# Hyena convolution: the butterflies on the spectral products moved from GpSimd to VectorE

### What is the reference?

```python
def bidir_long_conv(u, h_fwd, h_bwd, d):
    L = u.shape[1]
    k = jnp.concatenate([h_fwd, jnp.zeros_like(h_fwd[:1]), jnp.flip(h_bwd[1:], axis=0)], axis=0)
    y = jnp.fft.irfft(jnp.fft.rfft(u, n=2 * L, axis=1) * jnp.fft.rfft(k, axis=0)[None], n=2 * L, axis=1)[:, :L]
    return y + u * d

def hyena(v, gates, filt, d):
    z = v
    for o in range(HYENA_ORDER):
        z = gates[o] * bidir_long_conv(z, filt[:, o, 0], filt[:, o, 1], d[o].astype(F32))
    return z
```

### What was edited?

GpSimd has no work left in the convolution stage. The four to six operations that it did on each pair's products are now issued by VectorE, directly behind the sum `R[..., 0, :]` in `dve_first_part`. In each pair the even part (`ge`) now comes ahead of the odd part (`GA`). Semaphores, buffers and operations are otherwise the same.

```diff
@@ dve_first_part
                 dve.wait_ge(s.av, n + 1)
                 dve.tensor_tensor(s.R[n % 2][:, :, 0, :], s.pa[:, :, 0, :], s.pa[:, :, 1, :], ALU.add).then_inc(s.qv, 1)
+                s.butterfly(dve, n)
@@
-            def pool(s, pool):
-                for r in range(4):
-                    GA, GC, GB = s.GA[r % 2], s.GC[r % 2], s.GB[r % 2]
-                    if r >= 2:
-                        pool.wait_ge(s.yf, 5 * (r - 1))
-                    for i, t in enumerate(s.PAIRS):
-                        n = 4 * r + i
-                        R, B = s.R[n % 2], s.pb[n % 2]
-                        pool.wait_ge(s.bv, n + 1)
-                        if n >= 2:
-                            pool.wait_ge(s.gev, n - 1)
-                        pool.tensor_tensor(R[:, :, 1, :], B[:, :, 0, :], B[:, :, 1, :], ALU.subtract).then_inc(s.pq, 1)
-                        pool.wait_ge(s.qv, n + 1)
-                        pool.wait_ge(s.pq, n + 1)
-                        pool.tensor_tensor(GA[:, t], R[:, 0], R[:, 1], ALU.subtract).then_inc(s.ga, 1)
-                        if i % 2 == 0 and n:
-                            pool.wait_ge(s.g4, n)
-                        pool.tensor_tensor(s.ge[i % 2], R[:, 0], R[:, 1], ALU.add).then_inc(s.gev, 1)
-                        if i % 2:
-                            pool.wait_ge(s.gev, n + 1)
-                            pool.tensor_tensor(GC[:, i // 2], s.ge[0], s.ge[1], ALU.add).then_inc(s.g4, 1)
-                            pool.tensor_tensor(GB[:, i // 2], s.ge[0], s.ge[1], ALU.subtract).then_inc(s.g4, 1)
+            def butterfly(s, dve, n):
+                r, i = divmod(n, 4)
+                t, GA, GC, GB = s.PAIRS[i], s.GA[r % 2], s.GC[r % 2], s.GB[r % 2]
+                R, B = s.R[n % 2], s.pb[n % 2]
+                if r >= 2 and i == 0:
+                    dve.wait_ge(s.yf, 5 * (r - 1))
+                dve.wait_ge(s.bv, n + 1)
+                dve.tensor_tensor(R[:, :, 1, :], B[:, :, 0, :], B[:, :, 1, :], ALU.subtract).then_inc(s.pq, 1)
+                dve.wait_ge(s.qv, n + 1)
+                dve.wait_ge(s.pq, n + 1)
+                if i % 2 == 0 and n:
+                    dve.wait_ge(s.g4, n)
+                dve.tensor_tensor(s.ge[i % 2], R[:, 0], R[:, 1], ALU.add).then_inc(s.gev, 1)
+                dve.tensor_tensor(GA[:, t], R[:, 0], R[:, 1], ALU.subtract).then_inc(s.ga, 1)
+                if i % 2:
+                    dve.wait_ge(s.gev, n + 1)
+                    dve.tensor_tensor(GC[:, i // 2], s.ge[0], s.ge[1], ALU.add).then_inc(s.g4, 1)
+                    dve.tensor_tensor(GB[:, i // 2], s.ge[0], s.ge[1], ALU.subtract).then_inc(s.g4, 1)
@@ the list of stages in which GpSimd has work
-            run_block(nc, stages, stage_end, (Tail, Experts, MoeEnd, Retention, HyenaSplit), act_seq, dve_seq)
+            run_block(nc, stages, stage_end, (Tail, Experts, MoeEnd, Retention), act_seq, dve_seq)
```

### Where does the old version spend its time?

The page is one execution under the profiler, slowest core; times in us unless marked ns, Lnnn a source line. Parts: engine busy times, 40 slices in busy tenths (PEclk is TensorE's granted clock), DMA queues, the critical chain, the costliest instruction groups (busy, mean ns, idle before and its releaser), DMA issues. The chain is left out here.

```text
span 4238.6 us, 60813 instructions
## 1 busy us (share of the span) xinstructions
PE 4041.6 (95%) x26396; PEld 3549.0 (84%) x26396; DVE 1316.4 (31%) x3032; ACT 678.8 (16%) x1677; POOL 397.4 (9%) x363
## 2 busy tenths in 40 slices
PE   8999999989799999999998999999969999999996
PEld 4777786574499999999997888886459999999995
DVE  6434453575702121210004525334640000000003
ACT  0122221103210101111014111111411101111111
POOL 0000000253400000000004000000330000000002
PEclk9999999999899999999999999999979999999998
DMA  8400001224488888877773010103247777777775
GB/s 327 168 31 28 18 24 53 74 80 149 170 294 301 310 295 314 294 275 274 278 256 129 30 35 16 48 18 120 95 160 277 275 279 277 274 282 270 285 278 210
DMA packets 146852, 781.16 MB, mean 184 GB/s; under 512 B 14808, under 2 KB 51320, under 8 KB 100506
## 3 DMA queue, kind: packets, MB, share of 16 engines
q1 hardware_dynamic: 137370, 743.71, 47.1%
q0 software_dynamic: 9216, 33.56, 3.8%
HBM read 721.03 MB, written 56.20 MB: 183 GB/s over the span
## 5 line engine op out<-in xcount | busy, mean ns | idle before, releaser
L2329 PE MATMUL PS<-arena 128*128 128x144 f32 x11264 | 1440.9, 286 | 1.5 <-ACT arena L764 1.5
L2329 PEld LDWEIGHTS PS<-arena 128*128 128x128 f32 x11264 | 1406.3, 190 | 2.3 <-ACT arena L764 2.3
L2310 PE MATMUL PS<-arena 128*128 128x144 f32 x5632 | 742.7, 286 | 0.0
L2310 PEld LDWEIGHTS PS<-arena 128*128 128x128 f32 x5632 | 711.5, 190 | 1.6 <-DVE arena L2436 1.6
L2436 DVE TENSOR_TENSOR arena<-PS,arena 128x144 f32<-128x144 f32 x352 | 108.2, 307 | 1891.9 <-ACT arena L2401 1891.9
L2401 ACT ACTIVATE arena<-PS 128x144 f32<-128x144 f32 x352 | 102.1, 290 | 1697.9 <-PE PS L2329 1697.9
L1894 PE MATMUL PS<-arena 128*128 128x512 f32 x576 | 261.4, 603 | 2.3 <-PEq L3213 1.8
L2793 PE MATMUL PS<-arena 128*128 128x256 f32 x1152 | 253.3, 381 | 1.7 <-ACT arena L3009 1.7
L2840 PE MATMUL PS<-arena 128*128 128x256 f32 x1152 | 254.4, 379 | 0.0
L2267 POOL DMA_INDIRECT expert_sum<-arena x32 | 52.6, 1645 | 2066.4 <-DVE arena L2384 2066.4
L2793 PEld LDWEIGHTS PS<-arena 128*128 128x128 f32 x1152 | 218.4, 191 | 32.0 <-issue 2.8
(11 more groups left out here) (376 smaller groups left out, 3431.3 us busy)
## 6 DMA issues: line engine op xcount, KB each, us to landing
arena<-expert_panels SPq DMA_DIRECT2D x352, 1536.0 KB
arena<-ada_w SPq DMA_DIRECT2D x6, 4096.0 KB, 16.3
arena<-ada_w SPq DMA_DIRECT2D x12, 2048.0 KB
arena<-odd_w_in SPq DMA_DIRECT2D x16, 1024.0 KB, 6.2
arena<-hgrn_w SPq DMA_DIRECT2D x20, 512.0 KB, 4.0
arena<-filter_spectra SPq DMA_DIRECT2D x36, 256.0 KB, 2.9
mid_rows<-arena SPq DMA_DIRECT2D x18, 512.0 KB, 2.9
filter_spectra<-arena SPq DMA_DIRECT2D x16, 512.0 KB, 4.2
```

Of the source, the lines that this page charges most:

```text
L2310: m = pe.matmul(PS[:, m_ // 3, m_ % 3 * SLOTS:m_ % 3 * SLOTS + SLOTS], s.w2[n % RING][:, m_ * P:(m_ + 1) * P], s.hid[:, f, :], start=f == ...
L2329: m = pe.matmul(PS[:, 6 + n % 2, q * 256:q * 256 + SLOTS], s.w13[n % RING][:, q, k, :], s.xs[e % 2][:, k, :], start=k == 0, stop=k == KD - 1)
```

### How fast was the old version?

| | before |
|---|---|
| time, median of three runs | 4239.88 us (4237.44 to 4242.03) |
| the profiled execution: its time, its span | 4240.43 us, 4238.6 us |
| PE busy over the span | 4041.6 us (95%) |
| DVE busy over the span | 1316.4 us (31%) |
| POOL busy over the span | 397.4 us (9%) |
| mean granted TensorE clock | 0.981 |

### What happened to the run time?

Slower: a run takes 0.92% more time than it did.

The changed kernel takes 4278.23 us (median of four, 4276.36 to 4280.64) against 4239.3 us for the kernel before on the same chip (4237.44 to 4242.03). The ratio is 1.0092, 95% interval 1.008 to 1.0103: 38.9 us slower. The forecast was 4271 us, with a range from 4260 to 4282 us. The profiled execution of the changed kernel took 4280.64 us, with a span of 4278.8 us.

A forecast was written before the change was run, and what follows sets the result against it. VectorE was taken to pace the convolution stage, busy 99.09 of 109.16 us. Added work of 40 us, less 7 of idle time, 1.7 of sums and 1 in the tail, gave about +31 us: 4271 us, range 4260 to 4282.

The forecast's parts named there:

- The sum of the prediction: Whole kernel: new VectorE work less filled idle time, unstretched sums and the tail's gain, net about +31 us.
- New work: VectorE, convolution stage: 64 added operations and 16 dependences cost 43 us, 40 us of it ahead of the last first-part sum.
- the rival by which they would cost only 21 us: New operations cost 21 us, idle time fills whole, tail loses 4 us: about 4245 us; chance within 0.2% was 0.04.
- 1.7 us back: First-part sums on VectorE fall from 0.789 to 0.68 us without GpSimd beside them, 1.7 us in all.
- Seven of VectorE's 10 us of idle time fill up: Ahead of the last first-part sum, a later VectorE no longer meets most waits for PE: 7 us given back.
- A gain of 1 us behind the last first-part sum: Stage's tail: results ready sooner, `pe_out` starts about 4 us after the sum, then runs without waiting; 1 us gained.
- Later stages only shift: Stages behind the convolution stage start after its end and only move later, with no further cost or gain.

### Why was the prediction right, and where a term of it was off?

**The cause.** The convolution stage is paced by VectorE, and the change put 64 operations on it that had run on GpSimd, an engine with time to spare. Up to the last first-part sum (the sum `R[..., 0, :]`, behind which the moved operations stand) the stage grew by 36.98 us, and VectorE's busy time in it by 35.37 us. Taking 16 of the operations back to GpSimd made the kernel 11.5 us faster than the changed one; adding 16 operations without use to the changed kernel made it 8.2 us slower; adding 64 to the kernel before, with GpSimd still delivering every result, made it 82.1 us slower, and VectorE's busy time grew by 79.5 us in a stretch that grew by 79.9 us. That the results now come from another engine is not the cost, the time on VectorE is. The forecast of this direction, and of its cause, was right.

**A second cause, about a quarter of the loss, was missed.** The sum of the prediction was 31 us, the measured difference 38.9 us. With the same 64 operations issued behind the signals to TensorE and not ahead of them the kernel took 4267.5 us, 28.6 us above the kernel before: 10.3 us of the loss belong to the place. The measured time lay inside the range because the range left room for these misses; they had not been foreseen.

**Term by term:**

- *New work, 40 us up to the last first-part sum, of 0.60 us an operation and 0.29 us for the one that depends on the subtraction.* Nearly right. The pace was 0.60 us; the dependent operation started 0.79 us after the subtraction, not 0.89. By these, 59 operations and 15 dependences make about 38 us. (So the rival by which they would cost only 21 us, worded as "half the assumed pace" but reckoned with half the time, did not come about.)
- *1.7 us back, because first-part sums no longer meet GpSimd.* Right: their mean went from 789 to 683 ns, 16 x 0.106 = 1.7 us.
- *Seven of VectorE's 10 us of idle time fill up.* This step failed: idle time went from 10.07 to 11.68 us, of which some 1.6 us are the new dependences (1.6 us ahead of the even parts), so nothing was filled. Old waits did vanish (1.7 us for the inverse products), but VectorE was taken to be late and TensorE early. In the gating of the inverse products and in the context products the signal that TensorE waits for stands behind the butterfly, so a later VectorE makes TensorE later too: at the end of a round TensorE was released after 3.48 us without work, took 6.02 us at a granted clock of 0.75 for 20 matmuls that took 4.55 us at 1.00 where it was released sooner, and VectorE waited 1.96 us for it. With the butterfly behind the signals VectorE's idle time fell to 5.52 us: the filling that was forecast takes place when the signals are not held back.
- *A gain of 1 us behind the last first-part sum.* Wrong in sign: a loss of 1.1 us (19.54 to 20.62). The start of the output products was forecast well, 4 us after the sum (965.08 less 961.07). But they were taken to run at full pace, and after 10.07 us without work TensorE took 6.18 us for 16 matmuls and soon after 3.62 us for the next 16. The granted clock was 0.50 from 965.08 to 969.00 us, the lower of its two levels (1.2 GHz), and 1.00 over the next 16 (2.4 GHz); over the whole stretch it was 0.78.
- *Later stages only shift.* Right within the noise: 3294.90 and 3297.11 us.

With what the traces show put in, the sum reads 38 less 1.7, with nothing filled, plus 1.1: about 37.5 us, against 38.06 us in the profiled executions.

The tail and the idle time were both forecast as if TensorE would be waiting with its work done. How the 10.3 us divide between TensorE's late release and its lower clock was not tried by itself: no run kept the clock up with the signals late.

### What carries over to other kernels?

Work moved off a slower engine costs most of its time if the engine that takes it paces the stage: here 28.6 of about 38 us even with the signals ahead of it. The Trainium skill, in "GPSIMD Engine Reference", section 4.1 Engine selection, names VectorE for elementwise work on a tile because GpSimd is about twice as slow at it; here the traces agree on the single operation (one every 0.60 us on VectorE, 1.27 us on GpSimd) and the kernel still lost 38.9 us, since GpSimd's 1.27 us were hidden. If such work has to go on the pacing engine, put it behind the signals that release the other engines, not between a result and its signal: here the place alone was worth 10.3 us. And before counting on a busier engine to fill its idle time, look at who must be early for that, and what releases it.

### What did the runs show of the hardware?

VectorE and GpSimd slow each other when an addition on VectorE reads both operands from SBUF while GpSimd works. Alone such an operation on 512 elements took 0.68 us on VectorE, and 1.27 us on GpSimd while VectorE read from PSUM; side by side it took 1.74 us on VectorE at the median, and 1.59 to 1.71 us on GpSimd in the means of its groups. The Trainium skill, in "SBUF — State Buffer", section Who interferes with whom, says that a VectorE instruction with two SBUF inputs contends with a GpSimd instruction that reads SBUF, and that one with at most one SBUF input does not, outside the modes in which VectorE uses both of its ports: the traces agree, with 1.74 us for the first kind and, for VectorE's products with one operand in PSUM, means of 1212 ns with GpSimd working (the kernel before) and 1215 ns without (the changed kernel). So the division of the kernel before was better than its busy shares tell: most of VectorE's operations there read one operand from PSUM, only the 16 first-part sums met GpSimd, and GpSimd's 82.6 us of work (74.33 and 8.30 us in the two stretches) cost VectorE 1.7 us.
